# Routing and gathering between the second norm and the expert layer: what runs ahead of the last token tile's transposes

## What was changed

- In layer 0 the gate rows (four banks) are made before the last tile's transposes instead of after its modulation.
- In layer 1 the router's matmuls of the first latent tile, and the gate rows, stand before the last tile's transposes; only the latent row of the gate is made (two banks, not four). The second tile's router matmuls follow its modulation.
- Modulation of tile i-1 comes ahead of the squares and the norm of tile i on ScalarE and VectorE. Normed rows are split into high and low halves tile by tile, the first tile's into two buffers of its own.
- Rank, slot and one-hot steps are written for both tiles in one instruction where they can be; `pos_g` moves behind `S_all`. The gather starts with the first tile's `S_all` for four banks, then adds the second tile's.
- TensorE's wait for the modulated `hAll` moves into the first expert, by way of GpSimd and `hTe_ready`.

```diff
--- before.py
+++ after.py
@@ -256,6 +256,7 @@
         dn_w_hi = placed("dn_w_hi", HT_HI, [LAST_F, D])
+        first_parts = [placed("xn_first_hi", HT_LO + D, [D]), placed("xn_first_lo", Z + KD * TOK, [D])]
         dn_g = placed("dn_g", HT_LO, [LAST_F, 2, TOK])
@@ -269,6 +270,7 @@
             ("under_experts_3", [P, sum(sizes.values()) - sizes["R_mem"] - 2 * 2048 - 1024 - 6 * 2048], F32)])
+        xn_part = lambda part, t: xn_parts[:, part, t, :] if t else first_parts[part][:, :]
         view = lambda mem, off, **dims: mem[:, off:off + int(np.prod(list(dims.values())))].rearrange(
@@ -571,11 +573,12 @@
             pool.wait_ge(sem("x1_added"), LAYER_COUNTS["x1_added"] + 2 * len(tiles_q(DEPTH - 1)))
-            pool.memset(hAll[:, :, 2 * LAT:SPAN], 0.0).then_inc(sem("hTe_ready"), 1)
-            pool.wait_ge(sem("hTe_ready"), 1)
+            pool.memset(hAll[:, :, 2 * LAT:SPAN], 0.0).then_inc(sem("span_zero"), 1)
+            pool.wait_ge(sem("span_zero"), 1)
...
             pool.wait_ge(sem("hAll_v"), KD // 2)
+            pool.sem_inc(sem("hTe_ready"), 1)
             pool.wait_ge(sem("first_ready"), 1)
@@ -656,6 +659,15 @@
+            def route(t):
+                for k in range(KD):
+                    mm = pe.matmul(ps[:, 0, t * NE:(t + 1) * NE], hT[:, k, tk(2 + t)], router[:, k, :],
+                                   start=(k == 0), stop=(k == KD - 1))
+                    if k == 0:
+                        release(mm)
+                return mm
@@ -876,11 +888,21 @@
                 spent[0] += 4
+                if l == 0:
+                    all_taken(l, 2, 2)
+                    rows(l, [lambda k, c=c: mod[:, 0, 40 + k, c:c + 1] for c in range(2)], range(4, 8), "g2")
+                else:
+                    pe.wait_ge(sem("router_loaded"), 16)
+                    pe.wait_ge(sem("g1_ready"), 8)
+                    all_taken(l, 2, 1)
+                    route(0)
+                    rows(l, [lambda k: mod[:, 1, 40 + k, 1:2]], (1, 2), "g2")
                 turn_tile(l, 2, tq, len(tq) - 1)
                 all_taken(l, 2, len(tq))
+                if l:
+                    route(1).then_inc(sem("lg_psum"), 1)
                 if l == 0:
-                    rows(l, [lambda k, c=c: mod[:, 0, 40 + k, c:c + 1] for c in range(2)], range(4, 8), "g2")
                     for s in range(FT // 2):
@@ -945,14 +967,6 @@
-            pe.wait_ge(sem("router_loaded"), 16)
-            for t in range(2):
-                for k in range(KD):
-                    mm = pe.matmul(ps[:, 0, t * NE:(t + 1) * NE], hT[:, k, tk(2 + t)], router[:, k, :],
-                                   start=(k == 0), stop=(k == KD - 1))
-                    release(mm) if k == 0 else None
-            mm.then_inc(sem("lg_psum"), 1)
-            rows(1, [lambda k, c=c: mod[:, 1, 40 + k, c:c + 1] for c in range(2)], range(4, 8), "g2")
             pe.wait_ge(sem("sel_ready"), 1)
@@ -960,20 +974,26 @@
               .then_inc(sem("pos_psum"), 1)
-            pe.wait_ge(sem("g2_ready"), 8)
-            pe.wait_ge(sem("xn_split"), 1)
-            pe.wait_ge(sem("S_ready"), 1)
-            for k in range(KD):
-                if k >= 4:
-                    pe.wait_ge(sem(("hAll_a", "hAll_v")[k % 2]), (k - 4) // 2 + 1)
+            pe.wait_ge(sem("g2_ready"), 6)
+            def gather(k, t):
                 for part in range(2):
-                    for t in range(2):
-                        mm = pe.matmul(ps[:, 4 + k % 4, :], xn_parts[:, part, t, tk(k)], S_all[:, t, :],
-                                       start=(part == 0 and t == 0), stop=(part == 1 and t == 1))
-                mm.then_inc(sem("hAll_psum"), 1)
-            pe.wait_ge(sem("hAll_a"), KD // 2)
-            pe.wait_ge(sem("hAll_v"), KD // 2)
+                    mm = pe.matmul(ps[:, 4 + k % 4, :], xn_part(part, t)[:, tk(k)], S_all[:, t, :],
+                                   start=(part == 0 and t == 0), stop=(part == 1 and t == 1))
+                return mm
+            for t in range(2):
+                pe.wait_ge(sem("xn_split"), t + 1)
+                pe.wait_ge(sem("S_ready"), t + 1)
+                for k in range(4):
+                    mm = gather(k, t)
+                    if t:
+                        mm.then_inc(sem("hAll_psum"), 1)
+            for k in range(4, KD):
+                pe.wait_ge(sem(("hAll_a", "hAll_v")[k % 2]), (k - 4) // 2 + 1)
+                gather(k, 0)
+                gather(k, 1).then_inc(sem("hAll_psum"), 1)
@@ -1349,14 +1369,22 @@
                 act.wait_ge(sem("mod_ready"), ADA_PARTS * l + 3)
-                for i in range(len(tq) + 1):
-                    if i < len(tq):
-                        squares(l, 2, tq, i, added="x1_added")
+                def rows_hi(t):
+                    act.wait_ge(sem("xn_ready2"), NT + t + 1)
+                    act.activation(xn_part(0, t), xn[:, 2 + t, :], ACT.Copy).then_inc(sem("xn_hi_ready"), 1)
+                for i in range(len(tq)):
                     if i:
                         modulate(l, 2, tq, i - 1, A2, 24)
-                if l == DEPTH - 1:
-                    act.activation(xn_parts[:, 0, :, :], xn[:, 2:4, :], ACT.Copy).then_inc(sem("xn_hi_ready"), 1)
-                rows(l, 4, 4, "g2", lambda b: gate_rows[l][:, b // 2, (b % 2) * 512:(b % 2) * 512 + 512])
+                    if l and i:
+                        rows_hi(0)
+                    squares(l, 2, tq, i, added="x1_added")
+                if l == 0:
+                    rows(l, 4, 4, "g2", lambda b: gate_rows[0][:, b // 2, (b % 2) * 512:(b % 2) * 512 + 512])
+                else:
+                    rows(l, 2, 1, "g2", lambda b: gate_rows[1][:, 1, b * 512:b * 512 + 512])
+                    rows_hi(1)
+                modulate(l, 2, tq, len(tq) - 1, A2, 24)
                 if l == 0:
@@ -1787,20 +1815,32 @@
                 dve.wait_ge(sem("g1_ready"), before_layer("g1_ready", l) + 4)
-                for i in range(len(tq) + 1):
-                    if i < len(tq):
-                        t = tq[i]
-                        for h in range(2):
-                            n = before_layer("x1_added", l) + 2 * i + h + 1
-                            dve.wait_ge(sem("out_psum"), before_layer("out_psum", l) + 2 * i + h + 1)
-                            then(dve.tensor_tensor(mg_t[:, 0, :], gate_rows[0][:, t // 2, h * 512:h * 512 + 512],
-                                                   ps[:, TILE_BANKS[2][i] + h, :], ALU.mult))
-                            dve.tensor_tensor(x_res[:, t, h * 512:h * 512 + 512], x_res[:, t, h * 512:h * 512 + 512],
-                                              mg_t[:, 0, :], ALU.add).then_inc(sem("x1_added"), 1)
-                            dve.wait_ge(sem("x1_added"), n)
-                        norm(l, 2, tq, i)
+                def out_added(i, h):
+                    t = tq[i]
+                    n = before_layer("x1_added", l) + 2 * i + h + 1
+                    dve.wait_ge(sem("out_psum"), before_layer("out_psum", l) + 2 * i + h + 1)
+                    then(dve.tensor_tensor(mg_t[:, 0, :], gate_rows[0][:, t // 2, h * 512:h * 512 + 512],
+                                           ps[:, TILE_BANKS[2][i] + h, :], ALU.mult))
+                    dve.tensor_tensor(x_res[:, t, h * 512:h * 512 + 512], x_res[:, t, h * 512:h * 512 + 512],
+                                      mg_t[:, 0, :], ALU.add).then_inc(sem("x1_added"), 1)
+                    dve.wait_ge(sem("x1_added"), n)
+                def rows_lo(t):
+                    dve.wait_ge(sem("xn_hi_ready"), t + 1)
+                    dve.tensor_tensor(xn_part(1, t), xn[:, 2 + t, :], xn_part(0, t), ALU.subtract)\
+                       .then_inc(sem("xn_split"), 1)
+                for i in range(len(tq)):
+                    out_added(i, 0)
                     if i:
                         modulate(l, 2, tq, i - 1, A2, 24)
+                    if l and i:
+                        rows_lo(0)
+                    out_added(i, 1)
+                    norm(l, 2, tq, i)
+                modulate(l, 2, tq, len(tq) - 1, A2, 24)
+                if l:
+                    rows_lo(1)
                 if l == 0:
@@ -1837,26 +1877,21 @@
-            dve.wait_ge(sem("xn_hi_ready"), 1)
-            dve.tensor_tensor(xn_parts[:, 1, :, :], xn[:, 2:4, :], xn_parts[:, 0, :, :], ALU.subtract)\
-               .then_inc(sem("xn_split"), 1)
             dve.wait_ge(sem("lg_psum"), 1)
...
-            for t in range(2):
-                a3 = cmp_a[:, t, :].rearrange("p (e j) -> p e j", e=NE)
-                b3 = cmp_b[:, t, :].rearrange("p (e j) -> p e j", e=NE)
-                other = bc(lg[:, t, :].unsqueeze(1), [P, NE, NE])
-                own = bc(lg[:, t, :].unsqueeze(2), [P, NE, NE])
-                dve.tensor_tensor(a3, other, own, ALU.is_gt)
-                then(dve.tensor_tensor(b3, other, own, ALU.is_equal))
-                then(dve.tensor_tensor(b3, b3, lower[:, :, :], ALU.mult))
```

(37 more changed lines are left out.)

## The computation

```python
    for l in range(DEPTH):
        ...
        x = x + g1_l * mix[:, -n_lat:]
        ...
        h2_lat = modulate(rms_norm(x, norm2_g[l]), sh2_l, sc2_l)
        ...
        if l % 2 == 0:
            f = swiglu(h2, dense_w1[l // 2], dense_w3[l // 2], dense_w2[l // 2])
        else:
            f = moe_swiglu(h2, moe_router[l // 2], moe_w1[l // 2], moe_w3[l // 2], moe_w2[l // 2])
        x = x + g2_l * f[:, -n_lat:]

def moe_swiglu(h, router, w1, w3, w2):
    logits = (h @ router).astype(jnp.float32)
    top_val, top_idx = lax.top_k(logits, TOP_K)
    top_w = jax.nn.softmax(top_val, axis=-1)
    combine = jnp.sum(jax.nn.one_hot(top_idx, N_EXPERTS, dtype=jnp.float32) * top_w[..., None],
                      axis=-2).astype(h.dtype)
    y = jnp.zeros_like(h)
    for e in range(N_EXPERTS):
        y = y + combine[..., e:e + 1] * swiglu(h, w1[e], w3[e], w2[e])
    return y
```

## Baseline

| | before |
|---|---|
| median of 3 runs (lowest to highest) | 2190.54 us (2190.0 to 2192.21) |
| the profiled execution's own time | 2190.82 us |
| span of the profile | 2189.0 us |
| mean granted TensorE clock | 0.969 |
| busy share of the span: PE, DVE, ACT | 88%, 36%, 29% |
| share of the chain that ended last: PE, DMA, DVE, ACT, issue | 64%, 25%, 4%, 3%, 2% |
| HBM read | 489.48 MB, 224 GB/s over the span |

### Profiler output for the unedited kernel

One profiled execution on the slowest core, in us unless ns is written; L12 is line 12 of the kernel. 1 busy time (PEld: TensorE's weight loads), 2 busy tenths in 40 slices (PEclk: granted clock), 3 DMA queues, 4 the chain that ended last, 5 costly groups with the idle time before them and its releaser, 6 DMA issues.

```text
span 2189.0 us, 24798 instructions
## 1 busy us (share of the span) xinstructions
PE 1925.4 (88%) x9747; PEld 1208.7 (55%) x9748; DVE 793.5 (36%) x1114; ACT 627.8 (29%) x1004; POOL 147.5 (7%) x120
## 2 busy tenths in 40 slices
PE   5999999988999999899997779998789888777775
PEld 3755478866777788854985236653258622122221
DVE  3147643442222234567555026651068400000001
ACT  3225432341222223534442025540057300000001
POOL 0005700000000000007000000000000000000000
PEclk8999999999999999999997999999999999999999
DMA  7650012314544532330334997767999699999996
GB/s 310 241 199 20 1 48 68 115 78 148 189 163 154 193 115 89 99 97 1 115 117 151 410 346 265 250 204 290 409 372 375 253 405 405 410 405 410 405 410 256
DMA packets 173844, 492.05 MB, mean 225 GB/s; under 512 B 8706, under 2 KB 62376, under 8 KB 167592
## 3 DMA queue, kind: packets, MB, share of 16 engines
q1 hardware_dynamic: 171696, 488.14, 59.8%
q10 hardware_dynamic: 2040, 2.41, 0.3%
HBM read 489.48 MB, written 1.05 MB: 224 GB/s over the span
## 4 chain that ended last, share of the span: by engine, by line
PE 64%; DMA 25%; DVE 4%; ACT 3%; issue 2%; POOL 1%; SPq 0%; ACTq 0%; DVEq 0%
DMA ring<-in_moe_w 23%; PE ps L1024 7%; PE ps L1043 6%; PE ps L918 5%; PE ps L1073 4%; PE ps L898 4%; PE ps L902 4%; PE ps L901 4%; PE ps L844 2%; PE ps L848 2%; PE ps L847 2%; PE ps L810 2%; PE ps L796 2%; PE ps L819 2%; PE ps L1084 2%
## 5 line engine op out<-in xcount | busy, mean ns | idle before, releaser
L1043 PE MATMUL ps<-ring,R_mem 128*64 128x512 f32 (+3 forms) x2048 | 354.2, 505 | 84.6 <-DMA ring<-in_moe_w 74.8
L1043 PEld LDWEIGHTS ps<-ring,R_mem 128*64 128x64 f32 (+1 forms) x2048 | 113.2, 131 | 310.2 <-DMA ring<-in_moe_w 158.6
L1930 DVE TENSOR_TENSOR e_parts<-ring,e_parts 128x2048 fp32r<-128x2048 f32 x84 | 192.1, 2292 | 89.0 <-ACT e_parts L1427 88.6
L1084 PE MATMUL ps<-ring 128*64 128x512 f32 (+1 forms) x896 | 178.1, 551 | 45.0 <-DMA ring<-in_moe_w 39.6
L1948 DVE TENSOR_TENSOR R_mem<-R_mem,ps 128x512 f32<-128x512 f32 (+2 forms) x28 | 16.4, 587 | 536.5 <-PE ps L1043 536.5
L1427 ACT ACTIVATE e_parts<-ring 128x2048 fp32r<-128x2048 f32 x84 | 160.6, 1916 | 118.7 <-PE ps L1043 52.7
L570 POOL TENSOR_SCALAR arena<-arena,rinv 128x512 f32<-128x512 f32 (+1 forms) x96 | 128.4, 1353 | 914.0 <-DVE rinv L1744 912.9
L1024 PE MATMUL ps<-e_parts,he_parts 128*128 128x512 f32 x672 | 167.2, 403 | 11.6 <-issue 6.9
L1024 PEld LDWEIGHTS ps<-e_parts,he_parts 128*128 128x128 f32 x672 | 126.4, 192 | 47.7 <-issue 14.7
L898 PE MATMUL ps<-hT_hi,ffw_hi 128*128 128x512 f32 x352 | 139.2, 396 | 9.5 <-DMA ring<-in_dense_w 5.9
L1084 PEld LDWEIGHTS ps<-ring 128*64 128x64 f32 (+1 forms) x896 | 47.5, 129 | 168.0 <-issue 87.2
(11 more groups left out here) (283 smaller groups left out, 2918.7 us busy)
## 6 DMA issues: line engine op xcount, KB each, us to landing
ring<-in_moe_w SPq DMA_DIRECT2D x336, 1024.0 KB, 13.2
ring<-in_w_ada SPq DMA_DIRECT2D x48, 1024.0 KB, 7.1
ring<-in_dense_w SPq DMA_DIRECT2D x33, 1024.0 KB, 10.0
ring<-in_w_in SPq DMA_DIRECT2D x22, 1024.0 KB, 6.1
ring<-in_w_out SPq DMA_DIRECT2D x8, 1024.0 KB, 6.2
ring<-in_w_o_mla SPq DMA_DIRECT2D x8, 512.0 KB, 6.4
ring<-in_w_o_gqa SPq DMA_DIRECT2D x8, 512.0 KB, 7.4
ring<-in_w_in SPq DMA_DIRECT2D x4, 768.0 KB, 6.1
```

The source lines that it names most:

```text
L1043: mm = pe.matmul(ps[v.width * c:v.width * c + v.width, v.up_t[m] + half, at:at + wide], hTe[:, k, v.at:v.at + v.width], w[:, kk * cols + c ...
L1084: mm = pe.matmul(ps[v.width * cc:v.width * cc + v.width, v.y_t_bank, 0:n], gT_t(i)[:, v.width * c:v.width * c + v.width], w[:, at + cc * n ...
L1930: dve.tensor_tensor(e_parts[:, j % 3, 1, :], ring[x_slot(j)][:, 0:2048], e_parts[:, j % 3, 0, :], ALU.subtract).then_inc(sem("x_lo"), 1)
```

## On the chip

New time over old: 0.9922, so faster.

The kernel after takes 2172.60 us (median of 4 runs, 2170.81 to 2173.45) beside 2191.38 us for the kernel before in the same comparison (4 runs, 2190.0 to 2193.83): 18.8 us less by the medians. The ratio of the fast runs is 0.9922 with a 95% interval of 0.991 to 0.9934, which is 17.1 us (14.5 to 19.7). The span of the profiled execution fell from 2189.0 to 2170.8 us, 18.2 us.

The account below looks back on a forecast made before the run. The prediction took the handover before each mixer, where one engine waits for another and nothing overlaps, as the bound. Layer 0 -4, layer 1 -11.3 and clock -1.7 summed to -17 us: 2173.5 us, range 2168 to 2180.

Parts of the forecast that it names:

- Its rival: Idle stretches before the mixers: the gain is TensorE's granted clock, kept at full by filling them; no chance given.
- TensorE is idle while the last tile is normed: Handover to the mixers: TensorE busy 0.17 of 4.50 us, so work moved there costs nothing.
- A shorter handover moves all that follows: After the handover: weight transfers stand still until a matmul frees a slot, so all that follows should move.
- The feared slower weight stream: Experts: stream 2% slower over some 820 us loses 16 us; 2195 us with half clock; chance of slower 0.02.
- -6 for the gate rows: Layer 0: gate rows, 5.95 us behind the modulation, cost nothing in the idle stretch before the last transposes: -6 us.
- +2 for half clock at the start of the dense mixer: Layer 0: TensorE idles longer before the dense mixer and may start it at half clock: +2 us.
- -3.5 for half of the router: Layer 1: half of the router's 7.00 us goes ahead: -3.5 us.
- 1 to 3 us from the clock on transposes and router: Filled idle stretch: transposes and router may run at full clock, -1 to -3 us.
- -3.5 for the gate rows between logits and position matmuls: Layer 1: VectorE's rank work, estimated 2.3 us merged, replaces the rows' 5.78 us there: -3.5 us.
- -3 for VectorE between counts and gather: Layer 1: merged slots and a start on the first one-hot leave about 3 of 6.0 us: -3 us.
- The gather keeps its 9.9 us: Layer 1: the gather's 9.90 us stays unchanged.
- of the register reads behind it half is hidden, -1.3: Layer 1: about half of the first expert's 2.50 us of register reads hides behind the last modulation: -1.3 us.

## Review

### Why the prediction was right, and where a step of it was off

The forecast was 2173.5 us (2168 to 2180) and the kernel takes 2172.60. **The main cause of the gain is work that left the path between the last residual add and the first mixer matmul, in both layers:** that stretch fell from 17.3 to 9.7 us in layer 0 and from 41.4 to 28.7 us in layer 1. With the gate rows of layer 0 put back alone the kernel takes 2180.49 us. Its rival, that filling the idle stretch keeps TensorE's clock up and that this is the gain, holds for a smaller part: the kernel before with unread matmuls in its two waits, nothing moved, gained 4.4 us (2183.47 against 2187.87). Its stretch in layer 1 shrank from 41.4 to 38.2 us only, and not to 28.7.

That the total came out within 1 us is in part luck: layer 0 brought more than forecast, and some was lost where nothing was forecast.

- *TensorE is idle while the last tile is normed, and moved work costs nothing there.* Right: it was busy 0.17 of 4.50 us before and 3.80 of 4.40 us after, and the transposes start no later (4.13 us after the add, 4.23 before; the add is the start of VectorE's last gate multiplication before the second norm of a layer).
- *A shorter handover moves all that follows, since weights wait for slots.* Right: the experts take 1001.4 us from their first matmul, 1000.9 before. The feared slower weight stream (2% of some 820 us) didn't come. That stretch was itself taken too short: the 336 slabs of 1024 KB are 352 MB, some 860 us at 410 GB/s.
- *Layer 0: -6 for the gate rows, +2 for half clock at the start of the dense mixer, net -4.* Both terms were mis-sized, and the net measured -6.8 us between the two adds. The stretch to the first dense matmul fell by 7.6 us: the gate rows (5.95 us) left it, ScalarE's last copy of them (0.60 us) went with them, and the last transposes ran at full clock (1.09 instead of 1.94 us). Half clock came as forecast (0.50 over 477.9 to 481.2 us, 0.56 to 484.5), but from the first dense matmul to the next add the kernel after took only 0.8 us longer (662.8 against 662.0). With the rows put back the dense matmuls began at half clock as well, after a wait of 3.58 us, and between the two adds that kernel took 7.1 us longer than the kernel after. Further on, unchanged code of layer 0 and of the start of layer 1 ran at a fuller clock than before. The windows below (from:to, length, busy us of PE, PEld, DVE, ACT and POOL, granted clock, DMA share, GB/s), of the kernel before and of the kernel after, begin 0.5 and 0.1 us into the same transposes; from these to the next tile's it took 7.8 us before (879.47 to 887.27) and 6.4 after (874.91 to 881.32). That such differences repeat from run to run wasn't tried.

```profile
...
880.00:890.00 10.00, 10.00 (x48) 8.51 (x47) 7.19 (x15) 3.06 (x8) 0.00 (x0) 0.88 0.00 0
...
```

```profile
...
875.00:885.00 10.00, 10.00 (x53) 8.49 (x54) 7.54 (x15) 3.38 (x8) 0.00 (x0) 1.00 0.00 0
...
```

- *Layer 1: -3.5 for half of the router, and 1 to 3 us from the clock on transposes and router.* Right together, add to logits: 14.8 us before, 8.8 after, so -6.0. The sixteen remaining router matmuls take 1.94 us at full clock, where 32 took 7.00 at half.
- *-3.5 for the gate rows between logits and position matmuls.* It measured -2.2 (6.9 to 4.6 us from the copy of the logits to the counts). The rank work took 2.2 us, about as forecast (2.3), but TensorE waited for it, and then ran the position matmuls at half clock, 2.3 us instead of 1.0. The sum had left that out.
- *-3 for VectorE between counts and gather.* Right: 6.0 to 3.2 us. With the old VectorE steps and the old gather start put back alone, the first expert matmul came 3.5 us later.
- *The gather keeps its 9.9 us, and of the register reads behind it half is hidden, -1.3.* Together right: the gather took 10.3 us, and the whole stretch from its start to the first expert matmul 12.0 instead of 13.7 us, -1.7.

Layer 1 together was forecast as -11.3 and -1.7 for the clock, 13.0 us, and measured -12.7. The sum of 17 us was thus a little short of the 18.2 of the spans: layer 0 brought 2.8 us more than forecast and layer 1 0.3 less, and about 1.2 us were lost outside, 0.7 before the change acts and 0.5 in the experts.

On the clock: in the profiles the mean granted clock rose from 0.969 to 0.973. As time at half clock, 2 x (1 - clock) x span, that is 136 us before and 117 us after. The clock also differs between runs of one kernel: in two sets of 17 runs the kernel before had 0.966 to 0.974, with a mean of 0.971, and a straight line through each set gives 0.9 and 1.0 us less for each 0.001 more. The four runs of the kernel after have a mean of 0.974, so an estimated 3 us of the 18.8 go with the clock. For the kernel before with its two waits filled (mean 0.975 over 12 runs) the same line gives an estimated 4 us, and 4.4 were measured. That the clock sets the time in these runs, and not the other way round, isn't shown by the line alone.

The Trainium skill, page "TensorE: Matmul & The Clock Gate", section "HAM oscillation — how this bites in real kernels", counts half of the throttled time as lost. By that rule the filled waits, with 17 us less at half clock (mean clocks of 0.9751 and 0.9712), would be worth an estimated 8.5 us; 4.4 us were measured. The measurement decides. Of two matmuls of 512 columns the same page says, in the section "Wait — 56ns, not 53.3ns?", that they start 426.7 ns apart at 1.2 GHz and 215.7 ns at 2.4 GHz; the trace has 0.43 us at the start of the dense mixer (478.44 to 478.87), which agrees, and at full clock 0.227 us (ten starts from 465.70 to 467.74), about 5% above the page's figure.

What stays open: with the order of TensorE or the steps of VectorE in layer 1 put back alone, the time was 2175.63 and 2174.70 us, and both intervals overlap that of the kernel after. By the ratios to the kernel before they lose 1.8 and 2.4 us against the kernel after; with the 6.8 us of the gate rows of layer 0 that is 11 of the 17.1 us, in intervals of some 4 us each way. Their worth of 5.3 and 3.5 us is read from the stretch between the add and the first expert matmul, in one trace each, and not from the time. That TensorE's wait for the modulated rows moved into the first expert was not put back alone: TensorE's idle time before the first expert matmul fell from 3.82 to 1.73 us, and what did that is argued from the code.

### What to carry to other kernels

Look for the stretch in which the main engine waits for a chain of small steps of the others, and list what stands behind that stretch without needing its result: constant rows, the finished half of a product. Check that what the moved work reads is ready by then, as here the modulation had to go ahead of the norm. Then look at the granted clock behind every wait that is left: here a few unread matmuls in those waits were worth more than half of what the restructuring was (10.5 us against 17.1, both by the ratios to the kernel before).

### What the hardware showed that was not expected

- Filling three short waits of the kernel after (36 unread matmuls) took it from 2172.60 to 2160.51 us; by the ratios to the kernel before, 0.9922 and 0.9874, that is about 10.5 us. Only 2.5 us of it lie between the add of layer 1 and the first expert matmul. Mean clock 0.982 against 0.973, time at half clock 78 us against 117. In the experts, more than 100 us behind the last filled wait, the granted clock was fuller as well (from 100 to 200 us behind the first expert matmul 0.97 against 0.93). That wasn't expected, and why isn't known.
- TensorE can be busy all the time and stay at half clock: behind the modulation of layer 1 in the kernel with TensorE's order put back, the router's 32 matmuls took 7.00 us, and a window of theirs shows TensorE busy 6.91 of 7.00 us at a granted clock of 0.50, and busy 3.70 of 3.70 us at 0.50 right after:

```profile
...
1149.50:1156.50 7.00, 6.91 (x33) 6.91 (x33) 1.23 (x1) 0.98 (x2) 0.00 (x0) 0.50 1.05 406
1156.50:1160.20 3.70, 3.70 (x19) 3.70 (x18) 1.97 (x9) 0.60 (x1) 0.00 (x0) 0.50 0.62 246
...
```

- The same wait may or may not bring half clock: after 3.58 us of idle the dense mixer began at full clock in the kernel before and at half clock with the rows put back in the kernel after. A shorter wait brought it too: in the kernel after the router's matmuls ran at full clock, and after 2.26 us of idle the position matmuls ran at 0.50.
